# Final RMSNorm of a decoder layer moved from a stage of its own into the expert stage, with the last two slots' rows mended afterwards

## The chip, the cores and the metric

The program runs on one core of one Trainium2 chip. The metric is the device time of one execution in microseconds (us), and the median over the runs is compared. Engines are named as in the profile: PE (TensorE; PEld is its weight load), ACT (ScalarE), DVE (VectorE), POOL (GpSimd) and SP (SyncE, which only waits and issues DMAs).

## The reference, cut to what matters

One decoder layer over 2048 tokens of 1024 values: a mixer, a cross-attention over 256 memory tokens, a hierarchical mixture of experts, and a last RMSNorm over each token's row.

```python
x = x + hybrid_mixer(rmsnorm(x, g_mix), ...)
x = x + memory_cross_attention(rmsnorm(x, g_xattn), ...)
x = x + hierarchical_moe(rmsnorm(x, g_ffn), ...)   # 32 experts, 2 of them for each token
return rmsnorm(x, g_final)
```

A token's output row is ready for the last norm when both of its experts have added to it. Which experts these are is known only on the device.

## The kernel before, in words

The kernel is a row of blocks with a barrier of all engines between them: `mixer`, `folding`, `xattn` (L1018), `routing` (L1589), `moe` (L1757) and `finish` (L2262). Tensors that pass between blocks lie in device memory: `x1` after the mixer, `x2` after the attention (the residual that the experts add to), `h3` (the normed input of the experts). `x2` and `h3` have 128 rows behind the 2048 tokens, for padding.

**Attention (`xattn`).** One step for each of the 16 tiles of 128 tokens, software pipelined by hand: in step i PE scores tile i, turns the input of tile i+1 (`turn1`, L1448), and multiplies the probabilities of tile i-1. The input of tile i+1 goes through one buffer, `xa`: SP loads it in step i (L1134), ACT squares it (L1238), PE turns it (L1450). PE waits for it in the middle of its queue. SP's queue in one step: load `xa` of the next tile, load `xb` (the residual of tile i-1), store `x2`, store `h3` (L1142), wait until the `x2` store has landed. The first step is special: PE scores tile 0 and turns tile 1 after five of the eight chunks of that product (`score(0, lambda: turn1(1))`). Ahead of its steps SP issues the loads of `gain_ffn` and of the router's weights (L1110 to L1115), then waits for constants from POOL (`pads_set`, L1116) and stores empty lists and zero rows and loads the router's biases (L1117 to L1125). The load of tile 1 stands behind all of these, in step 0.

**Routing** writes the plan: sorted by expert, the token lists are cut into slots of up to 192 tokens, a wide block A of 128 and, where needed, a narrow block B of 64. Each slot has one expert. The number of slots is between 32 and 53 and lies in a register word (`active_slots`); in this execution there are 34 (408 weight splits at 12 a slot). The words of a slot say if it has a block B, if its neighbours have one, which experts it and its follower have, and (`GOES_ON`) if a slot follows.

**Experts (`moe`).** All engines run the same list of steps, written in `steps` (L1832): slot 0 unrolled, a loop over slots 1 to 31, then a loop of six groups of four, of which those slots run that exist (`slots > base`, `slots > i`); then code behind the loops for what is left of the last slot. Step i on each engine:

- PE: turns the hidden rows of slot i-1 (`turn_hidden`), multiplies slot i by gate and up (`gate_up`), turns the tokens of slot i+1 (`turn_wide`, `turn_narrow`), then multiplies the hidden rows of slot i-1 by down (`finish`, L2031). Behind the loops it does the hidden rows and the down product of the last slot.
- ACT and DVE: split each weight tile into a high and a low part (`high` L2083, `low` L2180): eight tiles of gate and up for slot i+1, four tiles of down for slot i. In the last slot's step there is no slot behind it; SP then only counts up the eight semaphores (`GOES_ON` is 0), and the eight splits are still made. ACT also moves the results of slot i-1 to `y_sb` (`result`, L2125; `lower_result`, and DVE's `sum_result`, for block B).
- POOL: gathers the tokens of slot i+1 from `h3` (L1906) and adds the results of slot i-2 to `x2` by an indirect DMA with accumulation (`add_slot`, L1912); then it waits until the add has landed (`added`), and counts up `y_free`. Behind the loops it adds the last two slots.
- SP: loads the weights (L1870 gate and up of the next slot, L1894 down of this one) into the twelve buffers of `moe_raw` as the splits free them.

**`finish`** starts when the barrier behind the last add is passed. SP loads all 16 tiles of `x2` (L2283), ACT squares them with a sum along the row (L2297), POOL makes the inverse root for two tiles at once (L2310, L2312), DVE multiplies by root and gain (L2320), ACT stores (L2291).

Of the kernel before, what the change touches and what calls it, by code (L numbers as in the profile page):

```python
# [21 lines left out]
F32 = mybir.dt.float32  # L22
# [995 lines left out]
def xattn(nc, keep, ins, memory, fold, x1, x2, h3, lists):  # L1018
# [4 lines left out]
    with ExitStack() as ctx:  # L1023
# [84 lines left out]
        def _(sp):  # L1108
# [19 lines left out]
            def step(i):  # L1128
                if has(i, 1):
# [5 lines left out]
                if has(i, -1):  # L1135
# [6 lines left out]
                    sp.dma_start(h3[bass.ds(row, P), :], h3_sb[:]).then_inc(h3_out, 16)  # L1142

# [4 lines left out]
            sp.wait_ge(rows_set, 32)  # L1148

        @block.gpsimd  # L1150
        def _(pool):
# [3 lines left out]
            def constants():  # L1155
# [29 lines left out]
                pool.wait_ge(lists_set, 16)  # L1185
# [29 lines left out]
            def step(i):  # L1215
                if has(i, 1):
                    root1(i + 1)
                if has(i, -1):
                    root3(i - 1)
                if has(i, -3):  # L1220
                    record(i - 3)
# [326 lines left out]
class Routed:  # L1548
# [7 lines left out]
    EXPERT, FOLLOWING, GOES_ON = 0, 5, 10  # L1556
# [32 lines left out]
def routing(nc, keep, ins, routed, staged, h3, lists):  # L1589
# [8 lines left out]
    with ExitStack() as ctx:  # L1598
# [17 lines left out]
        goes_on = sb("goes_on", [S1, 1])  # L1616
# [55 lines left out]
        def _(dve):  # L1672
# [65 lines left out]
            link(dve.tensor_tensor(goes_on[:], end[0:S1, EXPERTS - 1:EXPERTS], slot[:, 2:3], ALU.is_gt))  # L1738
            field(1, Routed.GOES_ON, goes_on[:])
# [17 lines left out]
def moe(nc, keep, ins, routed, staged, h3, x2):  # L1757
# [9 lines left out]
    CHECKED = 4  # L1767
    w_down = ins["w_down"]
    raw, w_hi, w_lo, index, tokens = staged.raw, staged.hi, staged.lo, staged.index, staged.tokens
    with ExitStack() as ctx:  # L1770
# [38 lines left out]
        out_ready = [sem(f"out_index_ready_{b}") for b in "AB"]  # L1809
        block = ctx.enter_context(nc.Block())  # L1810

# [16 lines left out]

        def slots_of(engine):
            return engine.value_load(routed.slots[0:1, 0:1], min_val=EXPERTS, max_val=SLOTS)  # L1830

        def steps(engine, step, unrolled=1):  # L1832

            for i in range(unrolled):
                step(i, word(engine, i))
            with engine.Fori(unrolled, EXPERTS) as i:
                step(i, word(engine, i))
            slots = slots_of(engine)

            with engine.Fori(0, -(-(SLOTS - EXPERTS) // CHECKED)) as c:  # L1840
                base = snap(engine, c * CHECKED + EXPERTS)
                with engine.If(slots > base):
                    with engine.Fori(0, CHECKED) as r:
                        i = snap(engine, base + r)
                        with engine.If(slots > i):
                            i = i.with_bounds(min_val=EXPERTS, max_val=SLOTS - 1)
                            step(i, word(engine, i))
# [20 lines left out]
        def _(sp):  # L1868
            def load_gu(expert, k, b):
                sp.dma_start(raw[:, b], gate_up_source(ins, expert, k)).then_inc(raw_in[b], 16)  # L1870

            def step(i, plan):
                experts = word(sp, i, 1)

                own, following = (snap(sp, field(sp, experts, f, 2) * PER_GROUP + field(sp, experts, f + 2, 3))
                                  for f in (Routed.EXPERT, Routed.FOLLOWING))
                goes_on = field(sp, experts, Routed.GOES_ON)

                def wait_free(u):
                    if not isinstance(i, int):  # L1880
                        wait_apart(sp, sp_passed, (lo_done, split(i - 1, u)))

                with sp.If(goes_on == 1):
                    for k in range(GU):
                        wait_free(k)
                        load_gu(following, k, staging(k))
                with sp.Else():

                    for k in range(GU):
                        wait_free(k)  # L1890
                        sp.sem_inc(raw_in[staging(k)], 16)
                for k in range(DN):
                    wait_free(GU + k)
                    sp.dma_start(raw[:, staging(GU + k)],  # L1894
                                 w_down[0, bass.ds(own, 1), k * P:(k + 1) * P, :].rearrange("e p n -> (e p) n")
                                 ).then_inc(raw_in[staging(GU + k)], 16)

            steps(sp, step)

        @block.gpsimd
        def _(pool):
# [38 lines left out]

            with pool.If(field(pool, word(pool, 0), Routed.SECOND) == 1):
# [4 lines left out]
            slots, plan = behind(pool)  # L1947
            last, done = (snap(pool, (slots - k) & 63).with_bounds(min_val=EXPERTS - k, max_val=SLOTS) for k in (1, 2))
            add_slot(done, Blocks(pool, word(pool, last)))
            add_slot(last, Blocks(pool, plan))  # L1950
# [3 lines left out]
        def _(pe):  # L1954
# [6 lines left out]
            def gate_up(i, b, last):  # L1961

                for u in range(GU):
                    if b == 0:

                        if not isinstance(i, int):
                            pe.wait_ge(lo_done, snap(pe, split(i - 1, u)))
# [18 lines left out]
            def down(i, b, last, final, between=None):  # L1986
                for k in range(DN):
                    if b == 0:

                        pe.wait_ge(lo_done, snap(pe, i * UNITS + GU if final else split(i - 1, GU + k)))  # L1990
# [40 lines left out]
            def finish(i, had_b, b_done, final=False, between=None):  # L2031
# [4 lines left out]
                with pe.If(had_b == 1):  # L2036
                    down(i, 0, False, final, between)
                    if not final:
# [3 lines left out]
                with pe.Else():  # L2042
                    down(i, 0, True, final, between)

            def step(i, plan):
# [6 lines left out]
                pe.wait_ge(xT_l[0], snap(pe, i + 1))  # L2052
                with pe.If(has_b == 1):
                    gate_up(i, 0, False)
# [309 lines left out]
```

## Time and profile before

| | |
|---|---|
| median of 3 runs | 2107.81 us (2105.74 to 2109.74) |
| the profiled execution, its own time | 2106.73 us |
| its span in the trace | 2105.0 us |
| PE busy in the span | 1945.0 us (92%) |
| DVE, ACT, POOL busy | 1210.4, 951.8, 386.4 us |

Times in rows are microseconds from the start of the span, unless marked ns. "Idle before" in brackets is how long the engine stood still ahead of a row, with what released it; "issue" means that nothing which the profile shows held it, so its own sequencer was at work. A small q behind the engine marks its queue of DMA issues or of control instructions; the busy time of a DMA issue is not that of the transfer. PEclk is the granted share of TensorE's clock: 1.00 is 2.4 GHz, 0.50 is 1.2 GHz.

### The profile page before, as it was taken

To read this page: it belongs to the slowest core of one execution; us is meant where nothing else is said; L and a number is where in the kernel's file an instruction comes from. 1 tells how busy PE (TensorE), PEld (TensorE's weight loads), DVE (VectorE), ACT (ScalarE), POOL (GpSimd) and SP (SyncE) were. 2 spreads that over 40 slices of the span, in tenths; PEclk is the share of its full clock that TensorE was granted. 3 is DMA by queue.
4 is the path that set the end of the run, shared out by engine and by line. 5 is a ranking of instruction groups with operands and counts; after the bars stand their busy time and mean duration, and the time that the engine had idled before them with its cause. 6 is when DMAs were issued, how large, how long until landed. Compare 5 with 4: busy or idle time off the path is not lost. (4 is left out here: it accounts for less than half of the span.)

```text
span 2105.0 us, 33345 instructions
## 1 busy us (share of the span) xinstructions
PE 1945.0 (92%) x9745; PEld 1620.0 (77%) x9746; DVE 1210.4 (58%) x1588; ACT 951.8 (45%) x1290; POOL 386.4 (18%) x488
## 2 busy tenths in 40 slices
PE   7999999999999998999999928999999999999960
PEld 6788888888887986888888716888888888888850
DVE  4643543543542652444444455788967887877753
ACT  4422331331330542333333225678856777777643
POOL 2220320220220001111111121223212132131112
PEclk9999999999999999999999958999999999999985
DMA  4523313413432432222222128899999899998938
GB/s 155 180 76 125 114 61 137 120 60 132 129 101 103 152 120 94 89 80 80 80 80 80 61 112 326 298 337 378 379 340 337 293 356 341 337 381 292 306 82 332
DMA packets 183514, 401.83 MB, mean 191 GB/s; under 512 B 15706, under 2 KB 95106, under 8 KB 183444
## 3 DMA queue, kind: packets, MB, share of 16 engines
q1 hardware_dynamic: 167524, 348.34, 45.6%
q0 software_dynamic: 12928, 42.59, 8.0%
q10 hardware_dynamic: 2992, 9.96, 1.2%
q8 instruction: 44, 0.72, 0.1%
q14 instruction: 26, 0.21, 0.0%
HBM read 344.45 MB, written 56.39 MB: 190 GB/s over the span
## 5 line engine op out<-in xcount | busy, mean ns | idle before, releaser
L2183 DVE TENSOR_TENSOR moe_w_lo<-moe_raw,moe_w_hi 128x1024 fp32r<-128x1024 f32 x408 | 472.7, 1217 | 52.5 <-ACT moe_w_hi L2090 48.8
L2090 ACT ACTIVATE moe_w_hi<-moe_raw 128x1024 fp32r<-128x1024 f32 x408 | 404.9, 1052 | 66.0 <-PE moe_ps L1984 47.5
L426 ACT ACTIVATE w_hi<-w_raw 128x1024 fp32r<-128x1024 f32 x82 | 86.9, 1060 | 312.6 <-PE mix_ps L111 229.1
L109 PE MATMUL moe_ps<-moe_w_hi,moe_xT_hi_A 128*128 128x512 f32 x544 | 217.2, 399 | 1.6 <-DVE moe_xT_both_B L2215 1.5
L111 PE MATMUL moe_ps<-moe_w_hi,moe_xT_lo_A 128*128 128x512 f32 x544 | 213.6, 393 | 0.0
L110 PE MATMUL moe_ps<-moe_w_lo,moe_xT_hi_A 128*128 128x512 f32 x544 | 213.2, 392 | 0.0
L530 DVE TENSOR_TENSOR w_lo<-w_raw,w_hi 128x1024 fp32r<-128x1024 f32 x82 | 100.9, 1232 | 177.9 <-ACT w_hi L426 177.7
L109 PE MATMUL mix_ps<-hT_hi,w_hi 128*128 128x512 f32 x512 | 200.7, 392 | 2.3 <-issue 2.3
L110 PE MATMUL mix_ps<-hT_lo,w_hi 128*128 128x512 f32 x512 | 199.3, 389 | 0.0
L111 PE MATMUL mix_ps<-hT_hi,w_lo 128*128 128x512 f32 x512 | 199.2, 389 | 0.0
L109 PEld LDWEIGHTS moe_ps<-moe_w_hi,moe_xT_hi_A 128*128 128x128 f32 x544 | 103.2, 190 | 23.3 <-issue 2.1
L111 PEld LDWEIGHTS moe_ps<-moe_w_hi,moe_xT_lo_A 128*128 128x128 f32 x544 | 103.0, 189 | 22.3
L110 PEld LDWEIGHTS moe_ps<-moe_w_lo,moe_xT_hi_A 128*128 128x128 f32 x544 | 103.3, 190 | 20.7
L109 PE MATMUL moe_ps<-moe_w_hi,hidT_hi_A 128*128 128x512 f32 x272 | 111.0, 408 | 6.8 <-DVE hidT_lo_A L2202 6.8
L109 PEld LDWEIGHTS mix_ps<-hT_hi,w_hi 128*128 128x128 f32 x512 | 96.1, 188 | 24.7 <-issue 5.2
L111 PEld LDWEIGHTS mix_ps<-hT_hi,w_lo 128*128 128x128 f32 x512 | 96.1, 188 | 20.1
L110 PEld LDWEIGHTS mix_ps<-hT_lo,w_hi 128*128 128x128 f32 x512 | 96.1, 188 | 19.5
L111 PE MATMUL moe_ps<-moe_w_hi,hidT_lo_A 128*128 128x512 f32 x272 | 107.2, 394 | 0.0
L110 PE MATMUL moe_ps<-moe_w_lo,hidT_hi_A 128*128 128x512 f32 x272 | 106.9, 393 | 0.0
L109 PE MATMUL att_ps<-B_hi,pT_hi 128*128 128x512 f32 x256 | 101.9, 398 | 1.5 <-DVE pT_lo L1412 1.5
L109 PE MATMUL mix_ps<-wo_hi,yT_hi 128*128 128x512 f32 x256 | 101.2, 395 | 1.2 <-ACT yT_hi L446 1.0
L110 PE MATMUL att_ps<-B_lo,pT_hi 128*128 128x512 f32 x256 | 100.4, 392 | 0.0
(348 smaller groups left out, 4114.6 us busy)
## 6 DMA issues: line engine op xcount, KB each, us to landing
moe_raw<-in_w_gate_dram SPq DMA_DIRECT2D x136, 512.0 KB, 7.6
moe_raw<-in_w_up_dram SPq DMA_DIRECT2D x136, 512.0 KB, 8.9
moe_raw<-in_w_down_dram SPq DMA_DIRECT2D x136, 512.0 KB, 7.0
w_raw<-in_w_in_dram SPq DMA_DIRECT2D x78, 512.0 KB, 3.8
xres<-in_x_dram SPq DMA_DIRECT2D x16, 512.0 KB, 3.3
x<-xres SPq DMA_DIRECT2D x16, 512.0 KB, 2.6
xa<-x SPq DMA_DIRECT2D x16, 512.0 KB, 3.8
xb<-x SPq DMA_DIRECT2D x16, 512.0 KB, 4.6
```

What stands on the lines that cost most here:

```text
L109: pe.matmul(out, ahi, bhi, start=first, stop=False)
L110: pe.matmul(out, ahi, blo, start=False, stop=False)
L111: return pe.matmul(out, alo, bhi, start=False, stop=last)
L426: act.activation(out, w_raw[:, u % 2], ACT.Copy).then_inc(hi_done, 1)
L530: dve.tensor_tensor(w_lo[:, u % 2], w_raw[:, u % 2], f32(w_hi[:, u % 2]), ALU.subtract).then_inc(lo_done, 1)
L2090: act.activation(w_hi[:, u], raw[:, b], ACT.Copy).then_inc(hi_done, 1)
L2183: dve.tensor_tensor(w_lo[:, u], raw[:, b], f32(w_hi[:, u]), ALU.subtract).then_inc(lo_done, 1)
```

## The change

`finish` is gone as a block; its work is in `moe`. The last existing slot leaves the loops (they run to `slots - 1`) and is written out once more (`last_step`, `step(..., ends=True)`), without the eight splits and the gather and turn for a slot that doesn't exist. The groups of four beyond the first are skipped by one test when there are at most 36 slots. The third last slot's add is the last one that POOL makes with accumulation. Behind it SP loads tiles of `x2` into the eight buffers of `moe_raw` that held gate and up, and the norm runs on them. The rows that the last two slots touch come out wrong this way and are overwritten: POOL gathers those rows of `x2` (`fix_row`, in the four buffers of the down weights), writes the second last slot's results to rows of a new tensor `late` and gathers them by the last slot's tokens, DVE sums up, the four blocks are normed and, once all 16 tiles have been stored, scattered over `out`.

`late` has to be zero first. In the attention, SP stores 128 zero rows for each tile behind the `h3` store, and once more for the padding. Two more edits stand in the attention: the load of tile 1's `xa` is issued ahead of SP's wait for `pads_set`, and POOL's wait for the lists stands ahead of the first record and no longer behind the constants. In the routing the word field `GOES_ON` (two DVE instructions) is gone.

```diff
@@ xattn, SP
+            sp.wait_ge(sq1, 2)
+            sp.dma_start(xa[:], x1[P:2 * P, :]).then_inc(xa_in, 16)
             sp.wait_ge(pads_set, 3)
...
-            for rows in (h3, x2):
+            for rows in (h3, x2, late):
...
             def step(i):
-                if has(i, 1):
+                if has(i, 1) and not is_first(i):
...
                     sp.dma_start(h3[bass.ds(row, P), :], h3_sb[:]).then_inc(h3_out, 16)
+                    sp.dma_start(late[bass.ds(row, P), :], zeros[:]).then_inc(rows_set, 16)
...
@@ moe, steps
-            with engine.Fori(unrolled, EXPERTS) as i:
+            with engine.Fori(unrolled, EXPERTS - 1) as i:
...
+            checked(EXPERTS - 1)
+            with engine.If(slots > EXPERTS + CHECKED):
+                with engine.Fori(1, -(-(SLOTS - EXPERTS) // CHECKED)) as c:
...
@@ moe, SP behind the loops
+            for k in range(DN):
+                load_down(last, own, k, ahead)
+            sp.dma_start(gain[:], ins["g_final"].unsqueeze(0).broadcast_to((P, D))).then_inc(gain_in, 16)
...
+            wait_apart(sp, sp_passed, (y_free[0], last * 1))
+            wait_apart(sp, sp_passed, (y_free[1], blocks.before))
+            for t in range(BUFFERS):
+                wait_apart(sp, sp_passed, (lo_done, split(ahead, t)))
+                load_row(t)
+            for t in range(TILES):
+                sp.wait_ge(scaled, t + 1)
+                sp.dma_start(out[0, t * P:(t + 1) * P, :], final_row(t)).then_inc(row_out[t % BUFFERS], 16)
+                if 0 <= t - AHEAD < TILES - BUFFERS:
+                    sp.wait_ge(row_out[(t - AHEAD) % BUFFERS], 16)
+                    load_row(t - AHEAD + BUFFERS)
@@ moe, POOL behind the loops
+            add_slot(third_last, Blocks(pool, word(pool, second_last)))
+            for k in range(2 * FIXED):
+                index_fix(k, (second_last, last)[k // 2])
+            roots(0, 2)
+            wait_apart(pool, pool_passed, (lo_done, last * UNITS + UNITS))
+            pool.wait_ge(fix_ready, 2 * FIXED)
+            for k in range(2 * FIXED):
+                gather_rows(fix_row(k), x2, k, fix_in[k])
+            keep_late(0, last)
+            with pool.If(after.had_b == 1):
+                keep_late(1, after.before)
...
+            roots(2, 4)
+            roots(4, 6)
+            for b in range(2):
+                pool.wait_ge(late_out[b], 16)
+                pool.sem_inc(late_kept, 1)
...
+            for b in range(2):
+                gather_rows(tokens[b][:], late, 2 + b, late_in[b])
+            for t in range(6, 12, 2):
+                roots(t, t + 2)
+            for k in range(2 * FIXED):
+                fix_roots(k)
+            for t in range(12, TILES, 2):
+                roots(t, t + 2)
+            for b in range(BUFFERS):
+                pool.wait_ge(row_out[b], 16 * TILES // BUFFERS)
+            for slot in range(FIXED):
+                for b in range(2):
+                    scatter_fix(2 * slot + b)
+                pool.wait_ge(fix_out, 32 * (slot + 1))
@@ moe, ACT: last_step ends, then the code behind the loops
+                for u in range(GU, UNITS):
+                    high(i, u, ahead)
+                square_rows(0, 2)
+                results(i, blocks)
...
             turned_hidden(slots, blocks.had_b, blocks.before)
-            results(slots, blocks)
+            square_rows(2, 8)
+            act.wait_ge(late_kept, 2)
+            act.wait_ge(fix_summed, FIXED)
+            results(slots, blocks, ends=True)
+            square_rows(8, 12)
+            for k in range(2 * FIXED):
+                square_fix(k)
+            square_rows(12, TILES)
@@ moe, DVE behind the loops
+            scale_rows(0, 2)
...
+            sum_fixes(0, ended.had_b, last, ended.before)
+            scale_rows(2, 8)
             sum_result(blocks.had_b, blocks.before)
+            sum_fixes(1, blocks.had_b, slots, blocks.before)
+            scale_rows(8, 12)
+            for k in range(2 * FIXED):
+                scale_fix(k)
+            scale_rows(12, TILES)
```

`sum_fix(k)` waits for the gathered rows, adds the late rows (for the last slot's two blocks) and the slot's own results, one DVE pass over 1024 columns each. `scatter_fix(k)` is a plain indirect write to `out` with a bounds check that drops the padding.

## Rows read from the trace of the kernel before

**Rows 1.** Windows: us, busy of PE, PEld, DVE, ACT, POOL (count), PEclk, DMA share, GB/s

```profile
791.00:798.00 7.00, 0.71 (x4) 0.24 (x2) 0.00 (x0) 0.00 (x0) 0.82 (x6) 0.89 0.58 225
798.00:803.00 5.00, 4.31 (x14) 3.75 (x15) 1.18 (x1) 3.44 (x4) 0.00 (x0) 0.50 0.24 74
900.00:1000.00 100.00, 100.00 (x551) 84.61 (x550) 49.29 (x128) 28.68 (x73) 14.67 (x29) 1.00 0.22 84
2080.00:2090.00 10.00, 0.00 (x0) 0.00 (x0) 6.07 (x6) 4.60 (x8) 1.77 (x4) 0.50 1.02 419
```

**Rows 2.** Timeline of the end: start, us, engine, line, operation [idle before <- releaser]

```profile
2045.37 0.39 PE L110 MATMUL moe_ps<-moe_w_lo,hidT_hi_A 128*128 128x512 f32 x1
2045.60 0.39 PE L111 MATMUL moe_ps<-moe_w_hi,hidT_lo_A 128*128 128x512 f32 x1
...
2048.07 1.58 POOL L1912 DMA_INDIRECT x<-y_sb_A,out_index_A  x1 [9.02 <-ACT y_sb_A L2125]
...
2059.27 0.35 SPq L2283 DMA_DIRECT2D x_tile<-x  x1
...
2094.88 3.54 ACTq L2291 DMA_DIRECT2D out_dram<-x_tile  x3
```

**Rows 3.** Timeline of the attention's first two tiles: SP, PE, DVE

```profile
784.89 0.51 SPq L1115 DMA_DIRECT2D w_router<-in_w_rt_dram  x1
...
795.48 5.69 SPq L1134 DMA_DIRECT2D xa<-x  x2
...
798.69 1.97 PE L1450 MATMUL att_ps<-ident,xa 128*128 128x128 f32 x8 [6.98 <-DMA xa<-x]
...
806.13 1.22 DVE L1389 TENSOR_REDUCE top<-att_ps 128x4 f32<-128x1024 f32 x1 [3.08 <-PE att_ps L111]
```

**Rows 4.** Timeline of one later tile of the attention: SP, ACT, PE

```profile
991.66 0.36 SPq L1142 DMA_DIRECT2D h<-h_sb  x1
993.03 0.35 SPq L1134 DMA_DIRECT2D xa<-x  x1
...
997.13 1.06 ACT L1238 ACTIVATE att_square<-xa 128x1024 bf16<-128x1024 f32 x1 [8.24 <-DMA xa<-x]
...
997.90 1.07 PE L1450 MATMUL att_ps<-ident,xa 128*128 128x128 f32 x8
```

**Rows 5.** Timeline around the last slots: POOL, ACT, DVE, PE

```profile
2009.78 1.74 POOL L1912 DMA_INDIRECT x<-y_sb_A,out_index_A  x1 [7.26 <-ACT y_sb_A L2125]
...
2024.22 3.90 ACT L2090 ACTIVATE moe_w_hi<-moe_raw 128x1024 fp32r<-128x1024 f32 x4 [4.40 <-PE moe_ps L1984]
...
2030.19 1.22 DVE L2221 TENSOR_TENSOR y_sb_B<-moe_ps,y_sb_B 64x1024 f32<-64x1024 f32 x1 [0.25 <-ACT y_sb_B L2131]
2037.29 0.69 DVE L2202 TENSOR_TENSOR hidT_lo_A<-moe_ps,hidT_hi_A 128x512 fp32r<-128x512 f32 x1 [5.87 <-issue]
...
2038.37 0.79 PE L109 MATMUL moe_ps<-moe_w_hi,hidT_hi_A 128*128 128x512 f32 x1 [6.85 <-DVE hidT_lo_A L2202]
```

**Rows 6.** Line L1840, PE's control instructions: op xcount: ns min/median/max, first to last start

```profile
L1840 PEldq ALU_OP  x6: 36/36/36, 2024.8 to 2028.7; - x6
```

**Rows 7.** Groups of the last stage, 2060 to 2105: xcount | busy us, mean ns | idle before

```profile
L2320 DVE SCALAR_TENSOR_TENSOR x_tile<-x_tile,final_r,gain_final 128x1024 f32<-128x1024 f32 x16 | 19.9, 1281 | 40.1 <-DMA gain_final<-in_g_final_dram 27.0 <-POOL final_r L2312 13.1
L2297 ACT ACTIVATE final_square<-x_tile 128x1024 bf16<-128x1024 f32 x16 | 16.9, 1057 | 29.3 <-DMA x_tile<-x 28.5
L2312 POOL TENSOR_TENSOR final_r<-final_r,final_half 128x2 f32<-128x2 f32 (+1 forms) x9 | 6.9, 768 | 0.8
L2310 POOL TENSOR_SCALAR final_r<-final_ss 128x2 f32<-128x2 f32 (+1 forms) x9 | 4.8, 535 | 24.9 <-ACT final_square L2297 24.9
L2297 ACT ACTIVATION_READ_ACCUMULATOR final_square<-x_tile 128x1 f32 x16 | 3.0, 186 | 0.0
```

**Rows 8.** Indirect DMAs of 128 rows, issue to landing: adds of `out_index_A`, then gathers of L1906

```profile
DMA to landing us min/median/max: 5.8/9.2/10.6
...
DMA to landing us min/median/max: 4.0/7.7/9.2
```

More of the change, by code:

```diff
@@ L1015, in _, with xattn @@
             heads(pe, step)
-def xattn(nc, keep, ins, memory, fold, x1, x2, h3, lists):
+def xattn(nc, keep, ins, memory, fold, x1, x2, h3, late, lists):
     with ExitStack() as ctx:
@@ L1754, in _, with moe @@
                 low(k)
-def moe(nc, keep, ins, routed, staged, h3, x2):
+def moe(nc, keep, ins, routed, staged, h3, x2, late, out):
     EARLY = GU - 1
     CHECKED = 4
+    FIXED = 2
+    BUFFERS = GU
+    AHEAD = 3
     w_down = ins["w_down"]
@@ L1872, in step @@
             def step(i, plan):
                 experts = word(sp, i, 1)
[L1875 to L1879, printed above, removed]
+                own, following = (expert_of(sp, experts, f) for f in (Routed.EXPERT, Routed.FOLLOWING))
+                for k in range(GU):
@@ L1880, in wait_free @@
                     if not isinstance(i, int):
[L1881 to L1891, printed above, removed]
+                        wait_apart(sp, sp_passed, (lo_done, split(i - 1, k)))
@@ L1892, in step @@
+                    load_gu(following, k, staging(k))
                 for k in range(DN):
[L1893 to L1896, printed above, removed]
+                    load_down(i, own, k)
             steps(sp, step)
+            last, plan = last_slot(sp)
+            own = expert_of(sp, word(sp, last, 1), Routed.EXPERT)
@@ L1946, in _, with roots @@
             steps(pool, step, 2)
[L1947 to L1950, printed above, removed]
+            last, plan = last_slot(pool)
+            second_last, third_last = (preceding(pool, last, k) for k in (1, 2))
+            def roots(t, until):
+                n = t // 2 + 1
+                pool.wait_ge(squared, until)
+                pool.tensor_scalar(root[:, t:until], ss[:, t:until], 1.0 / D, EPS, ALU.mult, ALU.add).then_inc(mean_ready, 1)
+                pool.wait_ge(mean_ready, n)
+                pool.tensor_tensor(root[:, t:until], root[:, t:until], half[:, t:until], ALU.pow).then_inc(root_ready, 1)
@@ new lines, in _ @@
+            after, until = Blocks(pool, plan), Blocks(pool, behind(pool)[1])
+            add_slot(third_last, Blocks(pool, word(pool, second_last)))
[7 more added lines that the diff above has]
+            keep_late(0, last)
@@ L1984, in both_halves, with down @@
                 return pe.matmul(out, stacked, lo, start=False, stop=ends)
-            def down(i, b, last, final, between=None):
+            def down(i, b, last, final, between=None, ahead=None):
                 for k in range(DN):
                     if b == 0:
-                        pe.wait_ge(lo_done, snap(pe, i * UNITS + GU if final else split(i - 1, GU + k)))
+                        pe.wait_ge(lo_done, snap(pe, ahead * UNITS + (GU + k + 1) if final else split(i - 1 if ahead is None else ahead, GU + k)))
                     for half in range(2):
@@ L2036, in finish @@
                 with pe.If(had_b == 1):
-                    down(i, 0, False, final, between)
-                    if not final:
+                    down(i, 0, False, final, between, ahead)
+                    if between is not None:
                         pe.wait_ge(xT_l[0], snap(pe, i + 2))
@@ L2042, in finish, with step @@
                 with pe.Else():
-                    down(i, 0, True, final, between)
-            def step(i, plan):
+                    down(i, 0, True, final, between, ahead)
+            def step(i, plan, ends=False):
                 blocks = Blocks(pe, plan)
@@ L2074, in _ @@
             steps(pe, step)
+            step(*last_slot(pe), ends=True)
             slots, plan = behind(pe)
@@ L2077, in _, with high @@
             turn_hidden(slots, blocks.had_b, blocks.here)
-            finish(slots, blocks.had_b, blocks.here, final=True)
+            finish(slots, blocks.had_b, blocks.here, final=True, ahead=preceding(pe, slots))
         @block.scalar
         def _(act):
-            def high(i, u):
+            def high(i, u, ahead=None):
                 b = staging(u)
@@ L2332, in hybrid_layer_kernel @@
             folding(nc, keep, ins, memory, fold, x1)
-            xattn(nc, keep, ins, memory, fold, x1, x2, h3, lists)
+            xattn(nc, keep, ins, memory, fold, x1, x2, h3, late, lists)
         routed = Routed(nc, ctx)
```

246 lines of the change are left out of this document (164 added, 82 removed).

## The prediction

> **What bounds the kernel now.** The windows come first, because one average hides three different stages. In the attention PE works for 100 us out of 100 at the full level of its clock, 2.4 GHz, while the DMA engines are busy for 0.22 of the time [rows 1]; there, only what makes PE wait costs anything. The one place in that stage where it waits long is the start: PE stands for 6.98 us until tile 1's input has landed [rows 3]. In the last stage it is the other way round: DMA is at 1.02, ACT and DVE at about half, PE at nothing [rows 1]. So the final norm is bound by moving 16 tiles in and 16 out.
>
> The end is a chain [rows 2]. The last product is issued at 2045.60. Its result is added to x2 at 2048.07, that add needs 5.8 us to land, the shortest of all adds [rows 8], so it is there at 2053.9. The barrier and the new block put the first load of the norm at 2059.27, and the span ends at 2105.0. That makes 59 us behind the last product, 13 of them add and barrier, 46 norm.
>
> Two smaller things show around the last slots [rows 5, 6]. DVE stands for 5.87 us on "issue" ahead of the last hidden rows, and PE waits for it: the sequencers go through five empty groups of slots, 3.9 us of control on PE, 0.78 us each.
>
> **The attention, part by part.** *Tile 1's load* leaves behind the router's weights, at 785.4 instead of 795.48. Where it went alone it took 3.2 us until PE could start [rows 3]. That gives 788.6, and PE comes to the turn at 798.69 - 6.98 = 791.7, so there are 3 us to spare for the small transfers queued ahead of it. The 6.98 us go. A part comes on top: behind the wait the granted clock is 0.50, which is 1.2 GHz [rows 1], and eight turns take 1.97 us where a warm tile shows 1.07 [rows 3, 4]. From 798.69 to 806.13 PE did eight turns and the 18 products that were left of tile 0. Warm, that is about 1.0 + 18 x 0.23 [rows 2] = 5.2 us instead of 7.4. Together **-9.2 us**. Nothing is late next, since PE is busy from there on. The bounds are 0 (something else holds PE there) and 9.2.
>
> *The zero rows.* Each tile gets one more store of 512 KB in SP's queue, behind the h3 store and ahead of the next xa load. The issue takes 0.36 us [rows 4], with its control instructions some 0.5. An xa load that follows 1.4 us behind the h3 store took 4.1 us until ACT could start, the one without a store ahead 3.2 [rows 3, 4], so a store just ahead may cost up to 0.9. The slack is small: the tile is there at 997.13 and PE turns it at 997.90, 0.77 us later. Least: 0.5 us, inside the slack, nothing. Most: 0.5 + 0.9 - 0.77 = 0.6 us for each of the 13 tiles of the steady part, 8 us. I take 0.2 us a tile, **+2.6 us**, nearer to nothing, because the DMA engines are three quarters idle there. xb and the x2 store stand behind the same store, but their users come some ten us later.
>
> *The small ones.* GOES_ON takes two short DVE instructions out of the routing, the new constant puts one POOL memset in front of the first gather; no row here prices them, I set them against each other at 0, and each is under 0.5 us if nothing covers it. Moving POOL's wait for the lists costs nothing, as POOL then waits for ACT's exponentials anyway.
>
> **The last slots.** PE meets two empty slots of the first group and a new piece of code between the second last and the last slot: two times 0.78 us of control, and the load of one more word. PE's queue held enough work to hide most of such control in the loop; I take 0.6, between 0 and 2.4. The turn of a slot that doesn't exist goes, 1.0 [rows 4]. So the down splits on ACT end at 2027.7 instead of 2028.1 [rows 5]. The eight wasted splits on ACT and DVE go too, but they lay beside PE's product. Then ACT squares tiles 0 and 1 (1.06 + 0.19 each [rows 7]), to 2030.2, and only then moves the second last results, two moves of 1.1, to 2032.4. DVE's sum takes 1.22, its control about 1, the hidden rows 0.69 [rows 5]: PE starts the last product at 2035.5 instead of 2038.37 and ends at 2043.1.
>
> **The new tail, in the trace's clock.** The third last add leaves at 2009.78 [rows 5] and lands 9.2 later [rows 8], at 2019. SP loads eight tiles by 2031, about one a us. Tiles 0 and 1 are there long before ACT comes. From there POOL leads:
> - roots of tiles 0 and 1: 0.54 + 0.77 = 1.3 us [rows 7], to 2031.5;
> - four gathers and two late writes, one each 1.6 us (the time that an add holds POOL [rows 2]), to 2041.2. The second late write leaves at 2039.6. For its landing the ends are 4.0 (shortest gather) and 5.8 (shortest add) [rows 8]; I take 4.5, since a write reads nothing back: 2044.1. The Trainium skill, "DMA: Bandwidth & Descriptors", section "Anatomy of one DMA — SWDGE (gpsimd) path", gives a fit of 2.0 us plus the bytes at 436 GB/s, 3.2 us for 512 KB. By that fit three landings would be 3.9 us shorter and the forecast 2084.5. The trace disagrees: no wide indirect DMA here landed in under 4.0 us;
> - two gathers of the late rows and the roots of tiles 6 and 7: 3.2 + 1.3, to 2048.7. DVE's queue is in order and stands in front of tile 6 until then, with tiles 2 to 5 done. Tiles 6 and 7: 2051.2;
> - the last slot's sums, three passes of 1.22 and their handshakes, to 2055.2. ACT moved the last result at about 2045, when late rows and sums had freed its buffer;
> - from here DVE is the bound: four tiles, four blocks, four tiles, 12 passes of 1.28 [rows 7] = 15.4, to 2070.6. ACT's 12 squares beside it (12 x 1.24 from 2049 on) and the loads of tiles 8 to 15, which leave when tiles 3 to 10 are stored, keep ahead;
> - the last store lands 3.2 later, at 2073.8;
> - the scatters start only then, in two rounds of two: 0.8 from wait to start, as the add shows, 1.6 for the second, 4.5 to land, 6.9 a round: 2087.6;
> - the end of the block. Before, 5.4 us lay between the landing of the last add and the next block's first load [rows 2, 8]; I take 4.5, as no new block starts: 2092.1.
>
> Against 2105.0 that is **-12.9 us**. So the norm is not hidden: 14 of the 16 tiles are scaled behind the last product. What goes is one add with its barrier and the stretch in which DMA alone set the pace; two rounds of scatters take much of it back.
>
> **Sum.** -9.2 + 2.6 - 12.9 = -19.5 us on the profiled execution's 2106.73: 2087.2. The median of the runs is 1.1 above that execution, so 2088.3; I say 2088.
>
> **The rivals.**
> *The early load buys nothing* (the load lands no earlier because the small transfers hold the queue, or PE is held by another wait there). For it: the order of SP's queue. Against: the 3 us to spare. It gives -10.3 us, 2097.5. Chance 0.15.
> *The landings in the tail are as long as in the busy part*, 9.2 instead of 4.5 [rows 8], because tile loads and stores run beside them. Three stand in a row: +14.1, a sum of -5.4, 2102.4. Against: the scatters come when all stores have landed. Chance 0.10, a part of it within the bound of no change.
> *The zero stores hold the attention* (slower). If the queue lets the xa load move only when the whole zero store is through, each load is late by 0.5 + 3.2 us, less the 0.77 of slack: 2.9 us a tile, 38 us over 13 tiles, and the sum is 38 - 9.2 - 12.9 = +16, 2123.7. It turns the sign from 22.1 / 13 = 1.7 us of stall, that is 2.5 us of delay a tile. For it: PE's slack of 0.77 is the smallest margin in the whole plan. Against: behind the h3 store the load lost only 0.9. The Trainium skill, same page, section "Queues, rings and completion order", says that each DMA engine takes descriptors in ring order, which speaks for this rival; by it the load would wait for that part of the zero store which is not yet through. The trace bears it out in part, by those 0.9 us. Chance 0.06.
> *The norm really runs inside the expert stage.* Then only last result, sum, square, root, scale, two rounds and the end would lie behind 2043.1, some 25 us: 2068, a sum of about -44, 2064. The order of DVE's queue is against it. Chance 0.04.
>
> **How the numbers follow.** The forecast keeps 0.65. The range 2078 to 2098 takes in the zero stores from 0 to 8 us, landings from 4.0 to 5.8, an end of the block from 3.5 to 5.4, and the first rival; second and third lie outside above, the last below. A measurement here tells 0.2%, 4.2 us, from no change. Faster than that: the forecast, the first and last rival and a half of the second, 0.89. Within it: the other half, 0.05. Slower: the third, 0.06.
>
> **What would show it.** In the changed profile: PE's first turn of an xa tile at about 791.7 with no idle ahead and the clock at 1.00; no idle ahead of the later ones (right) or 0.2 to 3 us on each (the zero stores); from the third tile on everything some 9 us earlier. The gap ahead of the last product about 3 us shorter. DVE standing on POOL's roots ahead of tile 6, then 12 passes in a row. Two rounds of scatters of about 7 us behind the last store. The forecast is wrong if the attention's period grows by over 0.6 us a tile, or if a round of scatters takes over 10 us.

## The result, and the profile after

The changed kernel takes 2096.96 us, median of 6 runs (2096.22 to 2099.42), beside 2106.77 for the kernel before (6 runs on the same chip): ratio 0.9956, interval 0.9946 to 0.9966. It is 9.8 us faster where 19.5 were forecast. The profiled execution took 2096.4 us, its span is 2094.7.

Where the time went is read by cutting each span at seven landmarks: SP's first load of `xa` in the attention, DVE's first, third and last maximum over the scores (`top`), ACT's gates (`silu_A`) of the second last and the last slot, DVE's last hidden rows (`hidT_lo_A`), the end of the span. Each number is the length of the stretch in that kernel's profile less its length before (40.5 us for the start, 335.5, 812.6, 25.6, 20.3 and 67.8 for the others; the 37.2 us between first and third maximum, and what lies ahead of the first load, stay out). The forecast counts its tail from the last product, 1.1 us behind the last hidden rows. The e-kernels come below.

| kernel | start | third to last maximum (zero rows) | to second last gate | to last gate | to last hidden rows | tail |
|---|---|---|---|---|---|---|
| forecast | -9.2 | +2.6 | 0 | -2.9 for both | (see left) | -10.0 |
| changed | -9.5 | +1.7 | -2.6 | +6.9 | -4.3 | -2.7 |
| e1_early_load | -9.3 | 0.0 | +0.5 | 0.0 | +0.2 | -0.1 |
| e2_no_far | -9.2 | +3.2 | -0.1 | +0.3 | -4.3 | -1.6 |
| e3_zero_behind | -9.3 | +0.6 | -0.3 | +6.7 | -4.3 | -2.6 |
| e4_one_root | -8.0 | +3.1 | -2.1 | +6.9 | -4.3 | -4.7 |
| e5_late_first | -9.2 | +2.4 | -2.2 | +6.7 | -4.3 | -1.0 |
| e6_dynamic | -9.3 | +1.8 | +1.2 | 0.0 | -4.3 | -1.8 |
| e7_hold_loads | -9.4 | +2.5 | +0.1 | +6.8 | -4.3 | +1.9 |
| e8_tail | -9.3 | +0.8 | -0.8 | 0.0 | -6.6 | +0.1 |
| e9_all_loads | -9.3 | +0.6 | -1.4 | 0.0 | -6.6 | -6.8 |
| e10_loads_only | -9.2 | +2.4 | -2.2 | 0.0 | -4.3 | -3.9 |
| e11_no_early | +1.1 | +2.5 | -1.6 | +6.6 | -4.3 | -2.7 |

The attention of the changed kernel, timeline of SP, PE and DVE, beside [rows 3, 4]:

```profile
785.60 2.42 SPq L1117 DMA_DIRECT2D xa<-x  x1
...
791.58 1.03 PE L1454 MATMUL att_ps<-ident,xa 128*128 128x128 f32 x8
...
796.78 1.22 DVE L1393 TENSOR_REDUCE top<-att_ps 128x4 f32<-128x1024 f32 x1 [1.77 <-PE att_ps L111]
...
829.11 0.43 SPq L1145 DMA_DIRECT2D late_rows<-zero_rows  x1
829.81 0.56 SPq L1136 DMA_DIRECT2D xa<-x  x1
...
835.32 1.09 PE L1454 MATMUL att_ps<-ident,xa 128*128 128x128 f32 x8 [1.44 <-DMA xa<-x]
```

PE's first turn of an `xa` tile starts at 791.58 with no idle time and takes 1.03 us. The window of [rows 1] around it reads 1.00 for the clock, 2.4 GHz:

```profile
791.00:798.00 7.00, 7.00 (x37) 5.80 (x36) 2.45 (x2) 3.46 (x4) 0.89 (x7) 1.00 0.73 299
```

Two tiles later PE waits 1.44 us for `xa`, whose load now goes out behind a zero store; most of the later tiles show no such wait here.

Between the second last and the last slot: the branch at L1875 on SP, PE and ACT (ns min/median/max), PE's weight loads and products, then windows with the columns of [rows 1]:

```profile
L1875 SPq COMPARE_BRANCH  x1: 45/45/45, 1974.9 to 1974.9; - x1
...
L1875 PEldq COMPARE_BRANCH  x1: 4167/4167/4167, 1992.4 to 1992.4; - x1
L1875 ACTq COMPARE_BRANCH  x1: 45/45/45, 1996.5 to 1996.5; - x1
```

```profile
1998.75 0.72 PEld L2081 LDWEIGHTS moe_ps<-ident,hidden_A 128*128 128x128 f32 x4 [4.44 <-issue]
1998.76 1.11 PE L2081 MATMUL moe_ps<-ident,hidden_A 128*128 128x128 f32 x4 [4.02 <-issue]
```

```profile
1990.00:1994.00 4.00, 4.00 (x19) 3.29 (x18) 4.00 (x5) 2.56 (x4) 0.00 (x0) 1.00 0.05 8
1994.00:1999.00 5.00, 0.98 (x5) 0.52 (x4) 5.00 (x6) 4.72 (x5) 0.00 (x0) 0.89 0.22 74
1999.00:2003.00 4.00, 4.00 (x14) 3.07 (x14) 1.81 (x3) 0.98 (x2) 1.69 (x1) 0.50 0.87 306
2003.00:2008.00 5.00, 5.00 (x19) 4.00 (x19) 0.00 (x0) 0.00 (x0) 0.00 (x0) 0.83 1.05 286
```

L1875 is the one test that skips the groups for more than 36 slots. PE's sequencer spends 4.17 us in it, the others 0.05 to 0.06. PE's products stand still for 4.0 us on "issue" (its weight loads for 4.4), and behind that the granted clock is 0.50, which is 1.2 GHz, over 4 us and 0.83 over the next 5. An estimate from these rows: 4.0 us idle and 4 x 0.50 + 5 x 0.17 = 2.9 us lost to the clock are the +6.9. e2 below tests it.

The tail, as the chain of waits goes (start us, us, what), then the windows:

```profile
2033.92 7.53 DMA late_rows<-y_sb_B,fix_index
...
2042.83 1.04 POOL moe_x_A L2017
...
2045.43 0.73 POOL final_root L2011
2046.19 1.29 DVE moe_raw L2398
2047.50 0.33 SPq L1949
2047.88 8.00 DMA moe_raw<-x
2055.90 1.16 ACT final_square L2279 x2
...
2059.06 1.29 POOL fix_root L2029
...
2061.99 1.29 POOL fix_root L2029
```

```profile
2032.00:2040.00 8.00, 6.83 (x23) 5.08 (x21) 6.07 (x6) 3.82 (x8) 6.60 (x7) 0.78 0.99 354
2040.00:2050.00 10.00, 0.00 (x0) 0.00 (x0) 4.53 (x4) 3.41 (x5) 3.04 (x5) 0.61 1.01 387
...
2060.00:2070.00 10.00, 0.00 (x0) 0.00 (x0) 6.61 (x6) 6.21 (x12) 9.25 (x10) 0.50 0.80 303
```

The DMA engines are full (0.99, 1.01) while the late rows are written and gathered, as they were in the old last stage [rows 1]. In this stretch the write takes 7.5 us to land, the load of tile 11 takes 8.0, and the late gathers 8.8 and 9.0; e5 and e7 below show the same transfers with less beside them. Then POOL leads with its small instructions. DVE's timeline shows who it waits for:

```profile
2051.97 1.23 DVE L2404 TENSOR_TENSOR moe_raw<-moe_raw,moe_x_A 128x1024 f32<-128x1024 f32 x1 [3.31 <-DMA moe_x_A<-late_rows,fix_index]
...
2063.94 1.28 DVE L2422 SCALAR_TENSOR_TENSOR moe_raw<-moe_raw,fix_root,gain_final 64x1024 f32<-64x1024 f32 x1 [0.72 <-POOL fix_root L2031]
2065.95 1.28 DVE L2422 SCALAR_TENSOR_TENSOR moe_raw<-moe_raw,fix_root,gain_final 128x1024 f32<-128x1024 f32 x1 [0.73 <-POOL fix_root L2031]
```

### The profile page after: what moved, and what is told of

Its sections match the earlier page's. It is cut to its first block and busy times, and to the rows that moved or that the text cites. A ratio compares the mean times of both kernels' runs of the same rounds, so it can differ in the third digit from the quotient of the medians.

```text
span 2094.7 us, 33099 instructions
## 1 busy us (share of the span) xinstructions
PE 1944.1 (93%) x9737; PEld 1619.2 (77%) x9738; DVE 1210.8 (58%) x1586; ACT 946.9 (45%) x1289; POOL 405.8 (19%) x502
## 5 line engine op out<-in xcount | busy, mean ns | idle before, releaser
L2354 DVE TENSOR_TENSOR moe_w_lo<-moe_raw,moe_w_hi 128x1024 fp32r<-128x1024 f32 x400 | 463.3, 1216 | 54.9 <-ACT moe_w_hi L2220 51.2
L2220 ACT ACTIVATE moe_w_hi<-moe_raw 128x1024 fp32r<-128x1024 f32 x400 | 397.0, 1052 | 67.2 <-PE moe_ps L2107 48.8
L110 PEld LDWEIGHTS mix_ps<-hT_lo,w_hi 128*128 128x128 f32 x512 | 96.1, 188 | 19.5
L1958 POOL COPY token_index_A<-block_tokens 128x1 uint32 (+1 forms) x33 | 31.1, 941 | 356.6 <-PE moe_ps L2081 180.2
```

The lines of the kernel that those rows point to most:

```text
L110: pe.matmul(out, ahi, blo, start=False, stop=False)
L1958: pool.tensor_copy(index[b][:], routed.tokens[0:(P, NARROW)[b], bass.ds(slot * 2 + b, 1)]).then_inc(index_ready[b], 1)
L2220: act.activation(w_hi[:, u], raw[:, b], ACT.Copy).then_inc(hi_done, 1)
L2354: dve.tensor_tensor(w_lo[:, u], raw[:, b], f32(w_hi[:, u]), ALU.subtract).then_inc(lo_done, 1)
```

## The experiments

Ratios are to the kernel before on the same chip, with the 95% interval.

**Which part of the change earned the gain.** e1 is the kernel before with the early load alone; e11 the changed kernel without it.

```diff
@@ xattn, SP (e1 adds it to before; e11 takes it out of the changed kernel)
+            sp.wait_ge(sq1, 2)
+            sp.dma_start(xa[:], x1[P:2 * P, :]).then_inc(xa_in, 16)
             sp.wait_ge(pads_set, 3)
...
-                if has(i, 1):
+                if has(i, 1) and not is_first(i):
```

> The kernel before with one part of the change alone: tile 1's input is loaded ahead of the wait for the constants. Theory (the shift that the changed kernel's trace shows ahead of its zero rows): the first DVE maximum of the attention starts some 9.3 us earlier than before, nothing gives it back later, and the run is 9 to 11 us faster than before (ratio 0.9948 to 0.9957); that is all that the whole change gained, so everything behind the attention is worth nothing in sum. Rival (the load only moves the wait to a later tile, the change's other parts earn the gain): 0 to 3 us faster.

2098.25 us, ratio 0.9957 (0.9944 to 0.9970): all of the changed kernel's gain, and nothing of it is given back later.

> The changed kernel with the early load of tile 1's input taken back; the norm inside the expert stage, the zero rows and the unrolled last slot stay. Theory (what PE loses ahead of the last slot and the zero rows take all that the shorter tail gives): within 3 us of the kernel before (ratio 0.9986 to 1.0014), PE's idle time of 7 us ahead of its first turn of tile 1 is back. Rival (the forecast's sum: zero rows 2.6 us lost, tail and last slots 12.9 us gained): 10 us faster than before, ratio 0.995.

2108.03 us, ratio 1.0011 (1.0002 to 1.0020). The idle time is back:

```profile
799.13 1.97 PE L1452 MATMUL att_ps<-ident,xa 128*128 128x128 f32 x8 [7.91 <-DMA xa<-x]
```

So the norm inside the expert stage, with its zero rows, was worth nothing as it was built, rather 2 us lost. The rest of the experiments asks where its gain went.

**The jump.** e2 leaves out the code for more than 36 slots; e6 keeps all numbers of slots in a loop whose end is the register.

```diff
@@ steps (e2 takes this out)
-            with engine.If(slots > EXPERTS + CHECKED):
-                with engine.Fori(1, -(-(SLOTS - EXPERTS) // CHECKED)) as c:
...
@@ steps (e6 has this in place of both loops and all tests)
+            with engine.Fori(unrolled, last) as i:
+                i = i.with_bounds(min_val=unrolled, max_val=SLOTS - 2)
+                step(i, word(engine, i))
```

> The changed kernel without the code for more than 36 slots (the groups of four behind the first one and their test are left out on every engine; this execution has 34). Theory (the jump): PE's sequencer spends 4.17 us in the branch over those groups because it lands on code that has not run yet, and a cold clock follows; without the jump the code behind is fallen into, PE's idle time ahead of the last slot's hidden rows goes from 4.4 us to under 1, and the run is 4 to 7 us faster than the changed kernel (ratio to before 0.9923 to 0.9937). Rival (new code is slow to reach however it is entered, or the two word loads make the wait): the idle time stays above 3 us and the run gains under 1.5 us.

> The changed kernel with a loop that runs to the register's number of slots in place of the group of four, its tests and the jump over the other groups; all numbers of slots are still served. Theory (the jump and the empty groups hold PE ahead of the last slot): PE's control instructions there shrink to the loop's end and two word loads, its idle time falls from 4.4 us to 0 to 1.5, no branch is longer than 1 us, and the run is 4 to 7 us faster than the changed kernel (ratio to before 0.9922 to 0.9937), as without the far groups or a little better. Rival (the last slot's code, never run before, is slow to enter in any form): idle time over 3 us and under 1.5 us gained.

e2: 2094.66 us, 0.9936 (0.9924 to 0.9947). e6: 2092.05 us, 0.9936 (0.9923 to 0.9950). PE's weight loads of the same hidden rows, e2 and then e6:

```profile
1998.08 0.42 PEld L2076 LDWEIGHTS moe_ps<-ident,hidden_A 128*128 128x128 f32 x4 [0.21 <-issue]
```

```profile
1997.79 0.59 PEld L2068 LDWEIGHTS moe_ps<-ident,hidden_A 128*128 128x128 f32 x4
```

The clock stays up in e2's window there:

```profile
1998.00:2002.00 4.00, 3.80 (x22) 2.96 (x21) 4.00 (x4) 4.00 (x5) 0.00 (x0) 1.00 0.07 11
```

The same new code behind the loops is reached without a wait once nothing is jumped over, so the jump was it, and not new code alone or the word loads. Whether its length counts or the unseen code at its end, no run separates. The column "to last gate" goes from +6.9 to +0.3 and 0.0. The run gains less than that, some 4 us by the ratios: the tail gets 0.9 to 1.1 us longer, and the stretch ahead of the second last gate, which scatters from kernel to kernel, is longer in these two profiles.

**The zero rows.**

```diff
@@ xattn, SP's step (e3)
                     sp.dma_start(xb[:], x1[bass.ds(row, P), :]).then_inc(xb_in, 16)
+                    sp.dma_start(late[bass.ds(row, P), :], zeros[:]).then_inc(rows_set, 16)
...
-                    sp.dma_start(late[bass.ds(row, P), :], zeros[:]).then_inc(rows_set, 16)
```

> The changed kernel with each tile's zero rows stored behind the load of xb, and no longer between the h3 store and the next load of xa. Theory (the zero rows delay the load of xa once, at the third tile, by the 1.67 us that the shifts show, and the later tiles have just enough slack): the shift of the attention's later tiles against before is -9.3 instead of -7.7, and the run is 1 to 2 us faster than the changed kernel (ratio to before 0.9947 to 0.9952). Rival (the step at the third tile is the clock's or another transfer's): the shift stays at -7.7 and the time does not move.

2097.04 us, 0.9952 (0.9939 to 0.9965): the time cannot tell it from the changed kernel. The profiles can: between `h3` store and `xa` load the zero rows cost 1.7 to 3.2 us in eight profiles, behind the `xb` load 0.6 to 0.8 in three.

**POOL's roots and the late rows' chain.**

```diff
@@ POOL (e4: one pair of instructions for four blocks)
-                pool.tensor_scalar(fix_root[0:n, ks], fix_ss[0:n, ks], 1.0 / D, EPS, ALU.mult, ALU.add).then_inc(fix_mean, 1)
+                pool.tensor_scalar(fix_root[:], fix_ss[:], 1.0 / D, EPS, ALU.mult, ALU.add).then_inc(fix_mean, 1)
...
@@ POOL (e5: late writes first, late gathers ahead of roots(4, 6))
-            for k in range(2 * FIXED):
-                gather_rows(fix_row(k), x2, k, fix_in[k])
             keep_late(0, last)
...
+            for k in range(2 * FIXED):
+                gather_rows(fix_row(k), x2, k, fix_in[k])
             roots(2, 4)
-            roots(4, 6)
...
```

> The changed kernel with the inverse roots of the four mended blocks made by one pair of POOL instructions in place of four pairs. Theory (POOL's instructions, 1.28 us beside a busy DVE, set the pace of the last twelve passes): the four passes over the mended blocks follow each other at 1.2 to 1.3 us in place of 2.0, and the last pass ends 2 us earlier, then held by the load of tile 15; 1.5 to 2.5 us faster than the changed kernel (ratio to before 0.9944 to 0.9949). Rival (loads and stores of tiles set the end of the last pass): the passes close up, but the last one ends as late as now, gain under 0.7 us.

2098.09 us, 0.9953 (0.9940 to 0.9966), no gain that the time can tell. In the profile the four passes close up and the tail is 2.0 us shorter than the changed kernel's, while this execution's attention was longer:

```profile
2066.17 4.86 DVE L2421 SCALAR_TENSOR_TENSOR moe_raw<-moe_raw,fix_root,gain_final 128x1024 f32<-128x1024 f32 x4 [1.58 <-POOL fix_root L2030]
```

> The changed kernel with POOL's order behind the loops changed: the two late writes leave ahead of the four gathers of x2 rows, and the gathers of the late rows leave ahead of the roots of tiles 4 and 5. Theory (the chain of two landings, late write and late gather, holds DVE ahead of the last slot's sums): the late gathers leave some 5 us earlier against the last hidden rows, the first sum with late rows starts 4 to 5 us earlier, the last DVE pass 3 to 5 us earlier; 2.5 to 5 us faster than the changed kernel (ratio to before 0.9932 to 0.9944). Rival (the loads and stores of tiles set the end, or the landings grow by what the issue gains): under 1 us faster, the late gather lands as late as now.

2098.03 us, 0.9970 (0.9958 to 0.9981): the time is the rival's, though the late rows did come earlier. The late writes, now ahead of the tile stores (DMA share 0.26 between 2026 and 2031), landed in 3.5 and 4.1 us in place of 7.4 and 7.5:

```profile
DMA to landing us min/median/max: 3.5/3.8/4.1
```

The late gathers left at 2037.34, 4.9 us earlier against the last hidden rows, landed in 7.1 and 6.7 us, and DVE no longer waited for them. But the x2 rows behind the late writes landed later, DVE did tiles 2 to 5 later, their stores and with them the loads of tiles 8 to 12 left later, and the tail grew by 1.7 us. So the order on POOL alone was not the bound; the next runs ask whether the transfers were.

**The transfers.** e7 keeps SP from loading tile 8 until the late rows are there.

```diff
@@ SP (e7)
+                    if t == AHEAD:
+                        for b in range(2):
+                            sp.wait_ge(late_in[b], 16)
```

> The changed kernel with SP waiting for the gathers of the late rows ahead of the load of tile 8, so that no tile is loaded and no tile behind the fourth is stored while they fly. Theory (the gather of the late rows takes 9 us because loads and stores of tiles fill the DMA engines beside it): its time from issue to landing falls from 9.0 us to 4 to 5.5. Rival (such a gather takes 9 us here anyway): 8 us or more. The time itself is expected 2 to 8 us slower than the changed kernel in both cases, since eight loads leave later.

2102.7 us in one run, 2.2 us under the kernel before. From issue to landing, the gathers of the late rows in the changed kernel and in e7:

```profile
DMA to landing us min/median/max: 8.8/8.9/9.0
```

```profile
DMA to landing us min/median/max: 4.3/4.4/4.5
```

Half of the landing was the tile transfers beside it. Then e8 puts everything in the order of need, and e10 and e9 give the second eight tiles buffers of their own (the last slot's gate and up weights are done with by then), e10 in the order of the changed kernel, e9 in that of need (with the second last slot's blocks mended earlier than in e8, so e9 differs from e8 in more than its loads).

```diff
@@ e8, on top of e6 and e3
-                square_rows(0, 2)
                 results(i, blocks)
...
+            roots(2, 8)
...
+            refills = {1: (0, 1), 4: (2,), 5: (3,), 6: (4,), 7: (5, 6, 7)}
...
@@ e10 on top of e6, e9 on top of e8
-            return raw[:, staging(t % BUFFERS)]
+            return raw[:, staging(t)] if t < GU else staged.spare[:, t - GU]
...
+            wait_apart(sp, sp_passed, (gu_used, last * GU + GU))
+            for t in range(BUFFERS, TILES):
+                load_row(t)
```

> The changed kernel with the loop to the register's number of slots, the zero rows behind the load of xb, and the tail in another order: ACT moves the second last results ahead of the first squares, the late writes leave first, the late gathers leave straight behind the gathers of x2 rows, one pair of POOL instructions for tiles 2 to 7 and one for the four mended blocks, and SP refills the buffers as soon as their stores have landed. Theory (each of these stood on the path): the last hidden rows 2 us earlier against the last gate, the sums with late rows 6 to 9 us earlier against the last hidden rows, the last pass 8 to 10 us earlier; 11 to 16 us faster than the changed kernel (ratio to before 0.988 to 0.9905). Rival (the tail is bound by moving 16 tiles in and 16 out, whatever the order): only the jump's 4 to 7 us and up to 2 us more.

> The kernel of e6_dynamic with one thing more: the second eight tiles are loaded at once into the buffers of the last slot's gate and up weights; the order of all engines stays that of the changed kernel. Theory (transfers): the late gather, with only four stores beside it, lands in 4 to 6 us in place of 9, ACT's squares of tiles 8 to 15 wait for no load, and the last pass ends 3 to 6 us earlier against the last hidden rows; 3 to 6 us faster than e6_dynamic (ratio to before 0.991 to 0.992). Rival (POOL's roots beside a busy DVE pace the last passes whatever the loads do): under 1.5 us gained.

> The kernel of e8_tail with the second eight tiles loaded at once, into the buffers of the last slot's gate and up weights (free when its gate and up product is done), and the four blocks of x2 rows gathered into the low weights' buffers beside them; so no load waits for a store. The order follows what is ready: sums and mending of the second last slot ahead of the tiles, the last slot's two blocks at the very end. Theory (the tail behind the last hidden rows is bound by 24 tile transfers of 1.25 us each that can't start, because eight buffers go round): all 16 loads have landed some 10 us after the last hidden rows, the last tile store leaves 10 to 16 us earlier against the last hidden rows than in e8_tail, 10 to 18 us faster than e8_tail (ratio to before 0.984 to 0.988). Rival (the chain of late write, late gather, sums, roots, or DVE itself is the bound): DVE passes without long waits, but the last pass under 5 us earlier, and under 5 us gained.

e8: 2090.62 us, 0.9925 (0.9912 to 0.9939). The last hidden rows come 2.3 us earlier, as expected, and the tail is 1.9 us longer than e6's: the end did not follow. e10: 2090.25 us, 0.9924 (0.9911 to 0.9938): 2.1 us off the tail, but the late write now takes 12.7 us beside the loads and the late gather still 8, against what was expected. The other half of the expectation came: DVE's 12 passes follow each other without a wait, 14.4 us in place of 19.7, with the same instructions on POOL as in the changed kernel:

```profile
2053.66 4.87 DVE L2388 SCALAR_TENSOR_TENSOR final_rows<-final_rows,final_root,gain_final 128x1024 f32<-128x1024 f32 x4 [0.15 <-DVE moe_raw L2394]
2058.46 4.86 DVE L2412 SCALAR_TENSOR_TENSOR moe_raw<-moe_raw,fix_root,gain_final 128x1024 f32<-128x1024 f32 x4
2063.24 4.86 DVE L2388 SCALAR_TENSOR_TENSOR final_rows<-final_rows,final_root,gain_final 128x1024 f32<-128x1024 f32 x4
```

So POOL's small instructions paced the passes only because the loads had let it start late; the rival is out. e9: 2083.45 us, 0.9897 (0.9882 to 0.9912), 22.8 us faster than before on that chip, by the ratios 6 us faster than e8 where 10 to 18 were expected. Its last store leaves 12.4 us earlier against the last hidden rows than e8's, as expected, but takes 8.7 us to land in place of 2.7. Its windows:

```profile
2020.00:2030.00 10.00, 7.44 (x24) 5.68 (x24) 7.25 (x7) 6.19 (x11) 7.34 (x7) 0.78 1.03 348
2030.00:2040.00 10.00, 0.00 (x0) 0.00 (x0) 5.60 (x5) 8.30 (x16) 5.78 (x7) 0.56 1.02 410
2040.00:2050.00 10.00, 0.00 (x0) 0.00 (x0) 9.61 (x9) 7.68 (x14) 6.60 (x6) 0.50 1.03 389
2050.00:2060.00 10.00, 0.00 (x0) 0.00 (x0) 7.78 (x7) 0.00 (x0) 1.17 (x1) 0.50 1.03 419
```

DMA is full for the whole 40 us, and DVE is busy for 9.6 of 10 us once the loads are in. For these 40 of the tail's 61 us the transfers set the pace; the rest is the last stores, two rounds of scatters and the end of the block. e9 beats both kernels.

## Why the prediction was right or wrong

The step that failed is the term of -12.9 us, last slots and tail: of it -0.1 is left (+6.9 - 4.3 - 2.7). The 2096.96 us lie inside the stated range, half a us from the first rival's 2097.5, by coincidence: that rival gave the early load nothing, and the early load earned all.

*Tile 1's load* was right in place and size: -9.2 forecast, -9.3 alone, with no idle time and the clock up. So the first rival is out.

*The zero rows* were right in size and wrong in form. The 2.6 us were built as 0.2 a tile; the profile of the changed kernel shows one wait of 1.44 us at an early tile and then tiles that come just in time. The third rival, a stall on every tile, did not come.

*The small ones* stay open: the stretch that holds them runs from -2.6 to +1.2 us over the kernels that have them, too far apart to read 0.5 us from.

*The last slots* failed in the step "two times 0.78 us of control, and the load of one more word [...] I take 0.6". It left out the jump over the other groups, which on PE is 4.17 us plus a clock at half: +6.9 us, far over its bound of 2.4. The rest of the step was right in kind: the shorter way from the last gate to the last hidden rows gives 4.3 us in every kernel that has it, 6.6 where ACT makes no squares ahead of the results.

*The tail* failed in two steps, "I take 4.5" for the landing and "the loads of tiles 8 to 15 [...] keep ahead"; with the second went "from here DVE is the bound". From the issue of the last late write to the end, 52.5 us were forecast and 60.8 measured:

| step | forecast | measured |
|---|---|---|
| late write lands | 4.5 | 7.5 |
| late gathers leave, roots, tiles 6 and 7 | 7.1 | 7.2 |
| DVE waits for the late gather | 0 | 3.3 |
| last slot's sums | 4.0 | 4.0 |
| 12 passes | 15.4 | 19.7 |
| last store lands | 3.2 | 2.8 |
| two rounds of scatters | 13.8 | 10.0 |
| end of the block | 4.5 | 6.3 |

The second rival had the mechanism (long landings beside tile loads and stores) and was held down by the argument that the scatters come when all stores have landed. That is true of the scatters, which were faster than forecast. It is not true of the late write and the late gather, which fly in the middle of them. A single pass took its 1.28 us as forecast. The 12 took 4.3 us more because DVE waited for POOL's roots: POOL had stood 6.3 us for the square of tile 11, whose load took 8.0, and then made one root after the other. e10, with those loads early, has the 12 passes in 14.4 us. In the end of the block, 4.84 of the 6.3 us are one DRAIN of POOL. The last rival, a norm that really runs inside the expert stage, is out: 65 us lie behind the last hidden rows.

The Trainium skill, "DMA: Bandwidth & Descriptors", section "Anatomy of one DMA — SWDGE (gpsimd) path", gives 2.0 us plus the bytes at 436 GB/s, 3.2 us for 512 KB. Where no tile flew beside them the trace comes near it after all, by the scatters of the changed kernel, against the recorded "no wide indirect DMA here landed in under 4.0 us":

```profile
DMA to landing us min/median/max: 2.0/2.8/3.5
```

The first round took 3.5 us for each of its two. The second took 2.2 and 2.0 and moved almost nothing:

```profile
2085.00:2089.00 4.00, 0.00 (x0) 0.00 (x0) 0.00 (x0) 0.00 (x0) 1.89 (x2) 0.50 0.03 2
```

The likely reason is the bounds check that drops the padding of the last slot; so the short second round is no price for 128 rows, and part of the 3.8 us that the rounds came out under the forecast is luck. Beside full DMA engines the trace does not agree: 7.5 us for the late write and 9.0 for the late gather. (The recorded sum by the fit, 2084.5, should read 2084.4.)

## What to carry to other kernels

Here a stage bound by transfers, moved under another one, gained little while its transfers could not start earlier, and most in the run that started them all early and in the order of need (e9). So count tiles against free buffers, and read the DMA share of the stretch where they will fly, before pricing any engine there. A landing is priced from rows of a stretch that is as full as the new place will be. Skip rare code with a loop that ends at the register's value and not with a jump over it, and test each part of a change alone: here one line earned all.

## What the hardware showed that was not expected

PE took 4167 ns for one taken branch over code that it had not run (3762 to 4207 in the five other kernels that have it), and 86 to 227 ns for its three short ones nearby in e2:

```profile
L1868 PEldq COMPARE_BRANCH  x3: 86/208/227, 1994.1 to 1995.8; - x3
```

The other engines paid 45 to 63 ns for the same jump. The Trainium skill, "Advanced Engine Details and Errata", section "Control Flow Timing", puts a compare-and-branch at about 108 ns: the short ones on PE lie on both sides of it (86, 208 and 227), the other engines under it, this one is some 40 times as long, and the measurement decides.
POOL's `TENSOR_SCALAR` over 128x2 values took 0.19 us at some places and 1.28 at others:

```profile
2036.55 1.28 POOL L2009 TENSOR_SCALAR final_root<-final_ss 128x2 f32<-128x2 f32 x1
...
2045.16 0.19 POOL L2009 TENSOR_SCALAR final_root<-final_ss 128x2 f32<-128x2 f32 x1
```

At the first DVE had a pass of 1.28 us running, at the second it stood still. A third, at 2057.13, again took 0.19, near the seam of two DVE passes (2.48 us from 2055.95). That a pass makes POOL wait until it ends is argued from this, not tried. The Trainium skill, "GPSIMD Engine Reference", section "8. Key points", says that the two engines share their SBUF interfaces and collide when a DVE instruction has two SBUF inputs, as these passes have (tile and gain); the two rows shown agree with it.
